# Fourteen chunks of the input product from seven half-size block products, all weight remainders on GpSimd

### Which function is being tuned?

```python
h = rmsnorm(x, norm1_g)                                   # (520, 1024)
q, kv_c, kv_s, kv_w, g_nsa, b_sc, c_sc, x_sc, x_lru, y_lru, g_mix = split(h @ w_in)
# q: 1024 columns, kv_c, kv_s, kv_w: 512 each, g_mix: 3 x 1024
u_nsa = o_nsa @ w_nsa_out
u_sc  = (b_sc * conv_u) @ w_sc_out
u_lru = (hs * gelu(y_lru)) @ w_lru_out                    # 512 -> 1024
gm = sigmoid(g_mix.reshape(B, T, 3, D_MODEL))
out = (gm[:, :, 0] * u_nsa + gm[:, :, 1] * u_sc + gm[:, :, 2] * u_lru) @ w_o
x = x + out
x = x + swiglu(rmsnorm(x, norm2_g))
```

### What was edited?

The C_MIX2 gate chunks, the query chunks and the key and value chunks (4 + 4 + 6 = 14) are each split into 2 x 2 blocks: two tiles of 128 output columns (m) by two groups of four k-blocks (j), with the tokens in two halves (a). The four output blocks of a chunk are made from seven block products in place of eight. Three products use weight blocks as they are (in part after sums in place), the others use sums of blocks that VectorE forms per chunk; the token side's four sums are formed once, in the C_MIX1 stage. ScalarE makes the rounded part of each of the seven factors, GpSimd each remainder, one factor of 128 x 512 at a time. VectorE and ScalarE assemble the four output blocks. ScalarE scales and moves the queries.

```diff
 # SyncE, stage C_MIX2 and after
+            def factors_made(n):
+                sp.wait_ge(*fac_lo_p(NQ * n + NQ))
+            def load_seven(n, col):
+                if n == N_Q + 1:
+                    sp.wait_ge(*sm_lo(4))
+                else:
+                    factors_made(n - 1 if n == N_Q else n - 2)
+                load(chunk_of(n), raw_of(n), w_in_k[:, :, col:col + CW], fresh=True)
...
-                with sp.Fori(1, 5) as i:
-                    load(c - 2 + 2 * i, 0, w_in_k[:, :, bass.ds(COL_GM + gate * D_MODEL - CW + i * CW, CW)])
-                    load(c - 1 + 2 * i, 1, wk[:, :, bass.ds(i * CW - CW, CW)], WT)
...
+                for i in range(4):
+                    if i:
+                        factors_made(i - 1)
+                        sp.wait_ge(*sm_lo(i))
+                    else:
+                        sp.wait_ge(lo_done, 2 * C_MIX2)
+                    load(c + 2 * i, 0, w_in_k[:, :, COL_GM + gate * D_MODEL + i * CW:][:, :, 0:CW], fresh=True)
+                    load(c + 2 * i + 1, 1, wk[:, :, i * CW:(i + 1) * CW], WT, fresh=True)
 # buffers and factors
+        def raw_of(n):
+            return 0 if n < N_Q else n % 2
+        def factor(n, q):
+            b = raw_of(n)
+            return (quad(b, 0, 0), sum_b[:, :, :], quad(b, 0, 1), quad(b, 1, 0), sum_a[:, :, :], quad(b, 1, 1),
+                    quad(b, 0, 1))[q]
 # GpSimd
+            def factor_lo(n, q):
+                pool.wait_ge(*fac_hi(NQ * n + q + 1))
+                nc.gpsimd.tensor_tensor(wsL[:, q, :, :], factor(n, q), wsH[:, q, :, :].bitcast(F32), ALU.subtract)\
+                    .then_inc(fac_lo_p.sem, 1)
+            for n in range(-1, SEVENS - 1):
+                if 0 <= n < N_Q:
+                    pool.wait_ge(*sm_hi(n + 1))
+                    nc.gpsimd.tensor_tensor(smL[:, :], raw[1][:, 0:WT * CW], smH[:, :].bitcast(F32), ALU.subtract)\
+                        .then_inc(sm_lo.sem, 1)
+                for q in range(NQ):
+                    factor_lo(n + 1, q)
 # ScalarE
+            def factor_hi(n, q):
+                if q in (0, 2, 5):
+                    act.wait_ge(raw_landed[raw_of(n)], 32 * (chunk_of(n) // 2) + 32)
+                else:
+                    act.wait_ge(*fac_sum(4 * n + {4: 1, 1: 2, 3: 3, 6: 4}[q]))
+                if n:
+                    act.wait_ge(*prod_done(NQ * (n - 1) + q + 1))
+                else:
+                    act.wait_ge(pe_done, 2 * C_MIX2 - (2 if q < 4 else 0))
+                nc.scalar.activation(wsH[:, q, :, :], factor(n, q), ACT.Copy).then_inc(fac_hi.sem, 1)
...
+            for n in range(SEVENS):
+                x = banks(n)
+                factor_hi(n, NQ - 1)
+                if n < N_Q:
+                    act.wait_ge(raw_landed[1], 32 * ((C_MIX2 + 2 * n) // 2) + 32)
+                    if n:
+                        act.wait_ge(*sm_done(2 * n))
+                    nc.scalar.activation(smH[:, :], raw[1][:, 0:WT * CW], ACT.Copy).then_inc(sm_hi.sem, 1)
...
+                act.wait_ge(*prod_done(NQ * n + 1))
...
+                nc.scalar.activation(p_first[:, :], x[0], ACT.Copy).then_inc(p_copied.sem, 1)
+                if n + 1 < SEVENS:
+                    factor_hi(n + 1, 0)
+                    factor_hi(n + 1, 1)
...
 # VectorE
+            def factor_sum(n, k):
+                b = raw_of(n)
+                if k == 0:
+                    dve.wait_ge(raw_landed[b], 32 * (chunk_of(n) // 2) + 32)
+                    if n:
+                        dve.wait_ge(*fac_lo_p(NQ * (n - 1) + 5))
+                    ins = nc.vector.tensor_tensor(sum_a[:, :, :], quad(b, 1, 0), quad(b, 1, 1), ALU.add)
+                elif k == 1:
...
+                    ins = nc.vector.tensor_tensor(sum_b[:, :, :], sum_a[:, :, :], quad(b, 0, 0), ALU.add)
+                elif k == 2:
+                    ins = nc.vector.tensor_tensor(quad(b, 1, 0), quad(b, 1, 0), quad(b, 0, 0), ALU.add)
+                else:
...
+                    ins = nc.vector.scalar_tensor_tensor(quad(b, 0, 1), quad(b, 0, 1), -1.0, sum_b[:, :, :],
+                                                         ALU.mult, ALU.subtract)
+                ins.then_inc(fac_sum.sem, 1)
...
+            for n in range(SEVENS):
+                x = banks(n)
+                more = n + 1 < SEVENS
+                if more:
+                    factor_sum(n + 1, 0)
+                    factor_sum(n + 1, 1)
+                dve.wait_ge(*p_copied(n + 1))
+                dve.wait_ge(*prod_done(NQ * n + 2))
...
+                nc.vector.tensor_tensor(u_neg[:, :], p_first[:, :], x[1], ALU.subtract).then_inc(post_done.sem, 1)
...
+                if more:
+                    factor_sum(n + 1, 2)
+                dve.wait_ge(*prod_done(NQ * n + 4))
+                nc.vector.tensor_tensor(u_pos[:, :], x[1], p_first[:, :], ALU.subtract).then_inc(post_done.sem, 1)
+                if more:
+                    factor_sum(n + 1, 3)
...
+                nc.vector.tensor_tensor(assembled(n, 1, 1), x[2], u_pos[:, :], ALU.add).then_inc(post_done.sem, 1)
...
+                nc.vector.tensor_tensor(assembled(n, 1, 0), x[3], u_pos[:, :], ALU.add).then_inc(post_done.sem, 1)
...
+                nc.vector.tensor_tensor(assembled(n, 0, 1), u_neg[:, :], x[2], ALU.subtract).then_inc(post_done.sem, 1)
 # TensorE
+            def seven(n):
+                x, before = banks(n), banks_before(n)
+                bank = (0, 1, 0, 1, 2, 3, 2)
+                for q in range(NQ):
+                    pe.wait_ge(*fac_lo_p(NQ * n + q + 1))
...
+                    if q == 2:
+                        pe.wait_ge(*p_copied(n + 1))
+                    if q in (3, 6):
+                        pe.wait_ge(*post_done(5 * n + {3: 1, 6: 3}[q]))
...
+                    for k in range(4):
...
+                        o = x[bank[q]]
+                        mm(o, wsH[:, q, k, :], xH, start=first, stop=False, skip_group_check=True)
+                        mm(o, wsH[:, q, k, :], xL, start=False, stop=False, skip_group_check=True)
+                        ins = mm(o, wsL[:, q, k, :], xH, start=False, stop=(k == 3), skip_group_check=True)
+                    ins.then_inc(prod_done.sem, 1)
...
-            with pe.Fori(C_MIX2 // 2, C_Q // 2) as i:
-                dense(2 * i, 0, KT, hH, hL)
-                dense(2 * i + 1, 1, WT, lrH, lrL)
-            with pe.Fori(C_Q // 2, C_KV // 2) as i:
-                for b in range(2):
-                    dense(2 * i + b, b, KT, hH, hL)
+            for n in range(N_Q):
+                seven(n)
+                small(n)
+            for n in range(N_Q, N_KV_):
...
+                seven(n)
...
+            for n in range(N_KV_, SEVENS):
+                seven(n)
```

More of the change, by code:

```diff
@@ L73 @@
 TABLES = 16
+NQ = 7
+T_1, T_2, T_3, T_4 = 0, 1, 2, 3
+N_MIX, N_Q, N_KV_ = 0, 4, 8
+SEVENS = 14
 V_WSC, V_WLRU, V_BLRU, V_BGATE, V_LAM, V_SSC, V_SLC, V_SH, V_ROWS = 0, 3, 7, 8, 10, 11, 27, 51, 59
@@ L169, in build @@
         lrL = over("lrL", [P, WT, T], F32R)
+        over = Region(t_off, v_off)
+        tH = over("tH", [P, 4, 4, HALF], F32R)
+        tL = over("tL", [P, 4, 4, HALF], F32R)
+        over = Region(ex_off, acc_off)
+        t_sum = over("t_sum", [P, 4, HALF])
+        over = Region(v_off, acc_off)
+        p_first = over("p_first", [P, HALF])
+        u_neg = over("u_neg", [P, HALF])
+        u_pos = over("u_pos", [P, HALF])
+        over.off = acc_off - size([P, 8, T])
+        sm_off = over.off
+        smH = over("smH", [P, WT * CW], F32R)
+        smL = over("smL", [P, WT * CW], F32R)
         over = Region(rest, eraA_off)
@@ L438, in build, with __init__, __call__ @@
         y_scaled_v = sem("y_scaled_v")
+        class Later:
+            def __init__(self, sem, count):
+                self.sem, self.count = sem, count
+            def __call__(self, value):
+                return self.sem, self.count + value
+        fac_sum = Later(normed, 8)
+        fac_hi = Later(x_evac_a, 4)
+        fac_lo_p = Later(consts_ready, 2)
+        prod_done = Later(x_turned, 8)
+        p_copied = Later(lam_exp, 1)
+        c11_out = Later(gate_tanh, 8)
+        post_done = Later(cx_ready, 8)
+        sm_hi = Later(la_act, 3)
+        sm_lo = Later(mult_sq, 1)
+        sm_done = Later(gate_mm, 8)
+        sm_used = Later(neg_la, 4)
+        gate_done = Later(hb_ready, 2)
+        q_moved = sem("q_moved")
+        t_summed = Later(xs_scaled, 2)
+        t_hi = Later(tok_rms, 6)
+        t_lo = Later(diag_ready, 2)
         block = ctx.enter_context(nc.Block())
@@ L449, in half, with quad, chunk_of, banks @@
             return slice(j * DH, (j + 1) * DH)
+        def quad(b, m, j):
+            return raw[b][:, :].rearrange("p (k m x) -> p k m x", k=KT, m=2)[:, 4 * j:4 * j + 4, m, :]
+        def raw_of(n):
+            return 0 if n < N_Q else n % 2
+        def chunk_of(n):
+            return C_MIX2 + 2 * n if n < N_Q else C_Q + n - N_Q
+        def factor(n, q):
+            b = raw_of(n)
```

(161 more changed lines are left out.)

124 lines of the change are left out of this document (115 added, 9 removed).

### What does the profiler show before the change?

The page is one execution under the profiler, slowest core; times in us unless marked ns, Lnnn a source line. Parts: engine busy times, 40 slices in busy tenths (PEclk is TensorE's granted clock), DMA queues, the critical chain, the costliest instruction groups (busy, mean ns, idle before and its releaser), DMA issues.

```text
span 1145.3 us, 20772 instructions
## 1 busy us (share of the span) xinstructions
PE 1119.0 (98%) x8528; PEld 1034.7 (90%) x8528; DVE 441.9 (39%) x631; ACT 362.5 (32%) x495; POOL 459.3 (40%) x265
## 2 busy tenths in 40 slices
PE   6999999999999999999999999999999999999997
PEld 5998999999999988865555699999999999999997
DVE  6867641021311231658663644443332333201142
ACT  5215242222111134344545223433232323221221
POOL 5352544254533414318611143434344444444540
PEclk9999999999999999999999999999999999999999
DMA  7426222332632223452217763232323222223221
GB/s 241 149 73 218 75 75 77 109 105 80 202 110 74 73 78 115 160 171 51 66 21 230 230 253 111 74 111 75 109 75 100 83 97 86 90 85 102 81 68 76
DMA packets 109558, 127.66 MB, mean 111 GB/s; under 512 B 10542, under 2 KB 102854, under 8 KB 107967
## 3 DMA queue, kind: packets, MB, share of 16 engines
q1 hardware_dynamic: 105608, 120.19, 33.7%
q10 hardware_dynamic: 3895, 6.70, 1.9%
HBM read 111.90 MB, written 16.17 MB: 112 GB/s over the span
## 4 chain that ended last, share of the span: by engine, by line
PE 92%; DVE 4%; DMA 2%; issue 1%; ACT 1%; DVEq 0%; SPq 0%; ACTq 0%
PE D L1912 71%; PE E L1912 6%; PE D L2169 4%; PE D L2154 1%; PE D L2155 1%; PE E L2131 1%; DVE nmax L1582 1%; PE E L2232 1%; DMA k<-k 1%; PE E L2097 1%; DVE obuf L1606 1%; PE E L2126 0%; PE E L2286 0%; DMA x_in<-in_x_prompt 0%; PE E L1953 0%
## 5 line engine op out<-in xcount | busy, mean ns | idle before, releaser
L745 POOL TENSOR_TENSOR w_lo<-w_raw,w_hi 128x1024 fp32r<-128x1024 f32 (+1 forms) x164 | 387.3, 2384 | 549.7 <-ACT w_hi L850 529.3
L850 ACT ACTIVATE w_hi<-w_raw 128x1024 fp32r<-128x1024 f32 (+1 forms) x164 | 157.4, 1008 | 283.0 <-PE D L1912 236.6
L1912 PE MATMUL D<-hH,w_hi 128*128 128x260 f32 x1152 | 238.5, 288 | 0.0
L1912 PE MATMUL D<-hH,w_lo 128*128 128x260 f32 x1152 | 232.5, 283 | 0.0
L1912 PE MATMUL D<-hL,w_hi 128*128 128x260 f32 x1152 | 232.1, 283 | 0.0
L1912 PEld LDWEIGHTS D<-hH,w_hi 128*128 128x128 f32 x1152 | 178.4, 189 | 5.7 <-issue 5.0
L1912 PEld LDWEIGHTS D<-hH,w_lo 128*128 128x128 f32 x1152 | 178.1, 189 | 0.0
L1912 PEld LDWEIGHTS D<-hL,w_hi 128*128 128x128 f32 x1152 | 177.8, 189 | 0.0
L1912 PE MATMUL D<-onH,w_lo 128*128 128x260 f32 x800 | 161.3, 283 | 0.0
L1912 PE MATMUL D<-onH,w_hi 128*128 128x260 f32 x800 | 161.2, 283 | 0.0
L1912 PE MATMUL D<-onL,w_hi 128*128 128x260 f32 x800 | 161.1, 283 | 0.0
(11 more groups left out here) (386 smaller groups left out, 1485.6 us busy)
## 6 DMA issues: line engine op xcount, KB each, us to landing
w_raw<-in_w_in SPq DMA_DIRECT2D x64, 512.0 KB, 5.0
w_raw<-in_w_ffn_in SPq DMA_DIRECT2D x44, 512.0 KB, 4.1
slot<-in_cache_kv SPq DMA_DIRECT2D x64, 128.0 KB, 2.5
w_raw<-in_w_ffn_out SPq DMA_DIRECT2D x16, 512.0 KB, 4.0
rows_b<-rnorm_d SPq DMA_DIRECT2D x8, 512.0 KB, 4.6
w_raw<-in_w_nsa_out SPq DMA_DIRECT2D x8, 512.0 KB, 7.0
win<-in_cache_win SPq DMA_DIRECT2D x4, 1024.0 KB, 9.4
w_raw<-in_w_o SPq DMA_DIRECT2D x8, 512.0 KB, 4.0
```

The source lines that it names most:

```text
L745: nc.gpsimd.tensor_tensor(wl[b][:, x], raw[b][:, x], wh[b][:, x].bitcast(F32), ALU.subtract)\
L850: nc.scalar.activation(wh[b][:, x], raw[b][:, x], ACT.Copy).then_inc(hi_done, 1)
L1912: ins = mm(out2[:, a, 0:HALF], lhsT, rhs[:, a * HALF:(a + 1) * HALF], start=first, stop=last)
```

### How long did it take before?

| | |
|---|---|
| median of 2 runs | 1148.51 us (1147.75 to 1149.26) |
| span of the profiled execution | 1145.3 us |
| PE busy | 1119.0 us (98%), 8528 matmuls |
| POOL (GpSimd) busy | 459.3 us (40%) |
| DVE (VectorE) busy | 441.9 us (39%) |
| ACT (ScalarE) busy | 362.5 us (32%) |
| chain that ended last | PE 92%, DVE 4%, DMA 2%, issue 1%, ACT 1% |
| granted TensorE clock | 9 (90% or more of full speed) in all 40 slices |
| DMA | 127.66 MB, mean 111 GB/s |

### What was expected?

The prediction took TensorE to bound the kernel where the change acts: 1148.5 us, less 20.2 for fewer matmuls, plus 26.5 of gate-chunk waits and 3 of allowance, gave 1158. It predicted 1157 us, range 1138 to 1168.

### What happened to the run time?

Change in run time: +3.3%.

The changed kernel takes 1187.06 us (median of 2 runs, 1186.88 to 1187.23) against 1148.51 before: ratio 1.0333, interval 1.0302 to 1.0364. It is slower by 3.3%. The forecast was 1157, range 1138 to 1168.

A forecast was written before the change was run, and what follows sets the result against it.

The forecast's parts named there:

- the wait in the gate chunks: Four gate chunks: TensorE waits because dense blocks share one raw buffer and VectorE runs in program order; 26.5 us.
- the allowance for the ten later chunks: 3 us for contention between VectorE and GpSimd and for waits at the stage's two ends.
- Twelve matmuls less per chunk: Fourteen chunks: 84 matmuls in place of 96, at 0.12 us each, saving 20.2 us, all on the chain.
- For the second and third chunk 7.5 us each: Gate chunks n = 1 and 2: fourth product could start at 4.3 us but waits for u_neg; 7.5 us twice.
- For the first chunk 10.8: Gate chunk n = 0: three factors' copies and remainders stand ahead of the small one; wait about 10.8 us.
- For the fourth 0.7: Gate chunk n = 3: the next load waits for less; wait about 0.7 us.
- The path given for the second and third chunk: Gate chunks n = 1, 2: load from 3.7 to about 9.7 us, two 0.7 sums, u_neg about 0.4, ending at 11.8.
- GpSimd's 8.8 to 10.2 us per chunk against TensorE's 10.1: Ten later chunks: seven remainders at 1.26 to 1.45 us each keep GpSimd under or at TensorE's time.
- The rival of the forecast: Ten later chunks: contention raises a GpSimd remainder to about 1.7 us, chunks take 12 us, 1174 us; slower case 8%.
- The 8% for slower by over 2%: Whole kernel: chance given to a slowdown of over 2%, beside 89% within 2% and 3% faster.

The follow-up runs named there:

- all three edits: Changed kernel with gate-chunk sums after the assembling operations, dense load before the small-remainder wait, and later chunks' fourth factor sum after block (1,1): 1157.08 us.

### Why was the prediction wrong: the waits were named, and sized at a little over half?

The forecast was 1157 us from 1148.5 - 20.2 + 26.5 + 3; measured were 1187.1. What failed is the size of two terms: the wait in the gate chunks (26.5 us said, 46.6 measured) and the allowance for the ten later chunks (3 us said, 11.3 measured). The main cause of the measured slowdown is the late load of the single raw buffer in the four gate chunks: these chunks lost 46.6 us, more than twice the 20.2 that the change saves, and 32.7 of them were waits for u_neg, the first of VectorE's operations that assemble the output blocks. The load of the next dense block waited for the small chunk's remainder, VectorE took that block's sums ahead of u_neg, and TensorE waited for u_neg. With those sums moved behind the assembling operations alone the kernel took 1167.9 us, with the load moved ahead of the small remainder's wait alone 1167.7, and with three quarters of GpSimd's factor remainders left out from the second chunk on 30.0 of the 32.7 us of waits for u_neg stayed.

- Twelve matmuls less per chunk, 20.2 us saved at 0.12 us each: right. Where the waits went, the ten later chunks took 112.7 us against 113.0 worked out from the kernel before. A product of the new form costs what the old ones cost.
- The wait in the gate chunks, 26.5 us: the mechanism was right, the term was mis-sized and measured 46.6: 32.7 of waits for u_neg, 3.9 of other waits, 8.0 of half clock and 2.0 of restarts and rest. For the second and third chunk 7.5 us each was said; 8.8 and 9.1 were measured, mostly since sum_b took 1.7 to 1.8 us and not 0.7. For the first chunk 10.8 was said; 12.7 and 3.3 for p_first (ScalarE's copy of the first product) were measured: the two halves of the load landed after 7.7 us and not 6, and the last factor's sum ended late. For the fourth 0.7 was said, and 2.1 measured. The path given for the second and third chunk also adds up to 11.5 us and not to the 11.8 that was printed; 12.9 and 13.3 were measured.
- The clock was left out of that term. After each wait of 8.8 to 12.7 us the granted clock was 0.50 and matmuls started 0.216 us apart in place of 0.12, 74 of them or 7.1 us; with 7 after the 3.3 us wait and two single ones it is 83 and 8.0 us. The kernel before had no such wait in this stage, so its rows showed only the upper level. The Trainium skill, "TensorE: Matmul & The Clock Gate", on the HAM clock gate, has an idle array at 1.2 GHz and a busy one at 2.4, and these rows agree. A forecast wait of this length should have carried its clock cost.
- The 3 us allowed for contention and the stage's ends in the ten later chunks: this step failed too, 11.3 us measured. The forecast weighed GpSimd's 8.8 to 10.2 us per chunk against TensorE's 10.1 and took VectorE's sums at 0.7. Both were slowed by each other: the same sum took 0.73 us beside an idle GpSimd and 1.62 beside a busy one, and the slowed sum stood in VectorE's order ahead of a block that TensorE needed. With three quarters of GpSimd's factor remainders left out all of these waits were gone. The amount of GpSimd's work alone is not the cause either: with the order mended and most of VectorE's sums left out, GpSimd made all its remainders and the ten chunks lost 5.2 us, nearly all of it around one wait.
- The rival of the forecast, a GpSimd remainder of 1.7 us and 1174 us, named the right pair of engines, for the smaller part of the loss. Remainders took 1.36 to 1.63 us on the mean, and the ten chunks about 1.1 us more each, not 2. The 8% for slower by over 2% was too little, since two terms (the clock, the sums' own slowing) could only add.
- The unchanged attention code behind the stage took 2.1 us more in the changed kernel (242.6 us in place of 240.5, up to the first product with the attention output), and 242.5 with three quarters of the factor remainders left out. In one profiled execution each it took 245.3 with the fourth factor sum moved alone, and 244.7 with most of the sums left out. No run was made to find why; it stays open.

With the load first, the sums behind the assembling operations in the gate chunks, and the fourth factor sum after block (1,1) in the ten later ones, the kernel took 1157.1 us, still 0.7% above the kernel before. It lost 12.6 us in the gate chunks and 15.3 in the ten later ones, and about 9 of these were half clock. 14.2 us of it hang on VectorE's sums: with most of them left out the kernel took 1142.9. How this divides between the sums' own time and their slowing of GpSimd was not measured, and no run moved ScalarE's copy of the first product (p_first) ahead of the factor and small-chunk copies that stand before it.

### What carries over to other kernels?

Fewer products are paid for in sums, copies and remainders on other engines; add up the loop through each single buffer (load, sums, copies, remainders, load) and compare it with TensorE's time per chunk before counting the matmuls saved. Look in each engine's program order for an operation that waits for the next chunk's load and stands ahead of one that this chunk needs: moving it, or the wait ahead of the load, was worth 19 us here each when done alone; both together, with a smaller edit, gave 30. Give a long TensorE wait its clock cost as well, here 7.1 us after three waits of 8.8 to 12.7 us. Several short waits can cost nearly as much: with the order mended no wait was over 3.3 us, and the lower clock still took about 9 us.

### What did the runs show of the hardware?

- An operation of VectorE with two SBUF inputs of 128x512 took 0.68 to 0.69 us by itself and, begun while GpSimd had a subtraction under way, 0.73 to 1.79 (median 1.67); GpSimd's subtraction went from 1.29 to 1.73 us. In the changed kernel all 34 operations that began so ended 0.55 us after the subtraction did. Where the subtraction was cut to 0.45 us, the sum that took 1.79 took 0.98. Operations of VectorE with one input in PSUM kept 0.42 us. The Trainium skill, "SBUF — State Buffer", "SBUF: two separate sides", says that the two engines share a pair of ports as an exclusive lock, held for the whole instruction, where VectorE's has two SBUF inputs and GpSimd's reads SBUF. The trace agrees: by the fixed 0.55 us the sum's time is not a share of bandwidth, it waits for the other's end.
- GpSimd's subtraction took 0.46 us on 128x128 and 1.29 on 128x512 (medians, with no factor sum beside it): a quarter of the work is 0.36 of the time.
- After waits of 8.8 to 12.7 us TensorE was at 1.2 GHz each time. Shorter waits cost clock as well, but not each time: with the dense load moved first, three waits of 2.1 us were followed by a granted clock of 0.64, 1.00 and 0.61 over 4 us. With all three edits, 24 matmuls ran slow after a wait of 2.8 us.
